# Two more waking passes, a later mean pass, and one product and one store for the second output bank

### Which function is being tuned?

```python
def reference(x, ...):                       # one layer, x is (1, 1024, 1024) float32
    h = _rmsnorm(x, norm_mix_g)
    a_val, a_gate, b_in = jnp.split(h @ w_in, [512, 1024], axis=-1)
    ya = _conformer_conv_mixer(a_val, a_gate, conv_a_w, conv_a_b, ln_a_g, ln_a_b)
    # GLU, causal convolution of 31 taps, LayerNorm over 512 channels, silu
    yb = _multiscale_pool_mixer(b_in, pool_w, pool_scale)
    # four groups of 128: window mean (2, 4, 8, 16) minus token, 128x128 map, scale
    x = x + jnp.concatenate([ya, yb], axis=-1) @ w_out
    gate, val = jnp.split(_rmsnorm(x, norm_ffn_g) @ w_up, 2, axis=-1)
    gate = _causal_dwconv(gate, conv_f_w, conv_f_b)          # 3 taps
    x = x + (jax.nn.silu(gate) * val) @ w_down               # 2816 channels
    return _rmsnorm(x, norm_final_g)
```

### What does the change do?

There are two more waking passes ahead of the input projection; the mean pass of the LayerNorm goes behind the last two tiles of `out_b(0)`; and bank 1 of the output is scaled by one operation over 512 columns and stored by one DMA.

```diff
-WARM_UP = (9, 6, 6)
+WARM_UP = (9, 6, 8)
...
-            for h in range(2):
-                first = BANK + h * HALF_BANK
-                sp.wait_ge(y1_ready, h + 1)
-                sp.dma_start(out[:, first:first + HALF_BANK], y[:, first:first + HALF_BANK]).then_inc(stored, 16)
-            sp.wait_ge(stored, 3 * 16)
+            sp.wait_ge(y1_ready, 1)
+            sp.dma_start(out[:, BANK:D], y[:, BANK:D]).then_inc(stored, 16)
+            sp.wait_ge(stored, 2 * 16)
...
-            for first in (BANK, BANK + HALF_BANK):
-                nc.vector.scalar_tensor_tensor(y[:, first:first + HALF_BANK],
-                                               bank[DOWN_BANK[1]][:, first - BANK:first - BANK + HALF_BANK],
-                                               fin_rstd[:, 0:1], fin_g[:, first:first + HALF_BANK],
-                                               ALU.mult, ALU.mult).then_inc(y1_ready, 1)
+            nc.vector.scalar_tensor_tensor(y[:, BANK:D], bank[DOWN_BANK[1]][:, :], fin_rstd[:, 0:1],
+                                           fin_g[:, BANK:D], ALU.mult, ALU.mult).then_inc(y1_ready, 1)
...
             out_b(0, range(KT - 2))
             group_map(1)
+            out_b(0, range(KT - 2, KT))
             pe.wait_ge(made, 3)
             pe.wait_ge(b_copied, CT)
             pe.wait_ge(conv_added, 2)
             channel_mean(LN_MEAN_BANK).then_inc(ln_mean_done, 1)
-            out_b(0, range(KT - 2, KT))
             out_b(1, range(KT - 2))
```

### Where does the old version spend its time?

How to read it: one execution, slowest core, us unless ns; L and a number is a source line. 1 busy time by engine, 2 the same in 40 slices (tenths; PEclk the granted TensorE clock), 3 DMA queues, 4 the chain that set the end, 5 groups by cost and what they waited for, 6 DMA issues and landing times.

```text
span 165.5 us, 3032 instructions; the slowest of 8 cores (162.7 to 165.5 us)
## 1 busy us (share of the span) xinstructions
PE 156.5 (95%) x1162; PEld 148.9 (90%) x1162; DVE 122.5 (74%) x176; ACT 99.5 (60%) x177; POOL 25.2 (15%) x38
## 2 busy tenths in 40 slices
PE   7949999999999999999999999999999999999970
PEld 7939999997999999989898999989899999989850
DVE  0661389998728497988888797978887897876882
ACT  4330698995397795829283737548283646856531
POOL 3000597899500000000000000000000000000000
PEclk9996999999999999999999999999999999999999
DMA  5999999999999999999999999999999999600003
GB/s 176 219 289 319 333 337 329 340 354 309 349 317 337 349 321 331 349 335 337 339 325 327 352 339 341 339 337 345 323 343 345 325 343 339 227 19 0 0 0 127
DMA packets 7501, 47.40 MB, mean 286 GB/s; under 512 B 960, under 2 KB 1344, under 8 KB 1984
## 3 DMA queue, kind: packets, MB, share of 16 engines
q1 hardware_dynamic: 7200, 46.95, 85.4%
q10 hardware_dynamic: 288, 0.27, 0.5%
HBM read 46.69 MB, written 0.52 MB: 285 GB/s over the span
## 4 chain that ended last, share of the span: by engine, by line
PE 90%; DMA 6%; ACT 1%; SPq 0%; issue 0%; DVE 0%; DVEq 0%; ACTq 0%
PE bank L924 36%; PE bank L918 24%; PE bank L821 16%; PE bank L863 9%; DMA ring<-units 6%; PE bank L981 2%; PE bank L950 1%; PE bank L853 1%; PE bank L1005 1%; PE bank L857 0%; SPq L323 0%; ACT xn L541 0%; DVE y L787 0%; DVEq L96 0%; ACT fin_std L545 0%
## 5 line engine op out<-in xcount | busy, mean ns | idle before, releaser
L659 DVE TENSOR_TENSOR w_lo<-ring,w_hi 128x2048 fp32r<-128x2048 f32 x18 | 41.0, 2290 | 2.9 <-ACT w_hi L412 2.8
L412 ACT ACTIVATE w_hi<-ring 128x2048 fp32r<-128x2048 f32 x22 | 41.8, 1901 | 0.0
L918 PE MATMUL bank<-xg,ring 128*128 128x130 f32 x352 | 41.1, 275 | 0.0
L918 PEld LDWEIGHTS bank<-xg,ring 128*128 128x128 f32 x352 | 40.3, 191 | 0.1
L522 ACT ACTIVATE taps<-gate,par 128x128 f32<-128x128 f32 x22 | 9.7, 488 | 25.4 <-DVE gate L734 25.4
L924 PE MATMUL bank<-w_hi,x_hi 128*128 128x256 f32 x88 | 24.9, 283 | 0.0
L924 PE MATMUL bank<-w_hi,x_lo 128*128 128x256 f32 x88 | 24.6, 280 | 0.0
L924 PE MATMUL bank<-w_lo,x_hi 128*128 128x256 f32 x88 | 24.6, 279 | 0.0
L821 PE MATMUL bank<-xn,ring 128*128 128x160 f32 (+3 forms) x160 | 21.0, 292 | 0.0
L821 PEld LDWEIGHTS bank<-xn,ring 128*128 128x128 f32 x160 | 20.8, 190 | 0.0
L368 POOL TENSOR_TENSOR prod<-u,par 128x780 f32<-128x780 f32 (+2 forms) x12 | 16.7, 1424 | 17.4 <-DVE u L583 15.9
(11 more groups left out here) (100 smaller groups left out, 177.2 us busy)
## 6 DMA issues: line engine op xcount, KB each, us to landing
ring<-units SPq DMA_DIRECT2D x43, 1024.0 KB, 23.2
x<-x_t SPq DMA_DIRECT2D x2, 320.0 KB, 3.1
fin_g<-final_g SPq DMA_DIRECT2D x1, 512.0 KB, 20.7
pw<-pool_w SPq DMA_DIRECT2D x1, 256.0 KB, 23.1
out<-y SPq DMA_DIRECT2D x2, 128.0 KB, 2.2
out<-y ACTq DMA_DIRECT2D x1, 256.0 KB, 2.1
par<-table SPq DMA_DIRECT2D x1, 155.0 KB, 12.3
par<-table ACTq DMA_DIRECT2D x1, 4.0 KB, 3.0
```

The costliest lines, as they stand in the source:

```text
L412: nc.scalar.activation(w_hi[:, s % SPLIT, :], ring[:, n % RING, :], ACT.Copy).then_inc(unit_hi, 1)
L659: nc.vector.tensor_tensor(w_lo[:, s % SPLIT, :], ring[:, n % RING, :], w_hi[:, s % SPLIT, :].bitcast(F32), ALU.subtract).then_inc(value_lo ...
L918: mm = nc.tensor.matmul(pair_of(FGATE_BANK[i % 2], N1)[:, t, :], w[:, t, k, :], x1g[:, k, :], start=k == 0, stop=k == KT - 1)
```

### How fast was the old version?

| what | value |
|---|---|
| time, median of 3 runs | 165.32 us (165.28 to 166.06) |
| the profiled execution's own time, and its span | 167.28 us, 165.5 us |
| spans of cores 0 to 7 | 165.5, 163.5, 162.7, 164.0, 163.1, 164.0, 162.8, 163.2 us |
| busy on core 0: TensorE, VectorE, ScalarE, GpSimd | 156.5, 122.5, 99.5, 25.2 us |
| granted TensorE clock of core 0, 10 to 12, 12 to 14, 14 to 16 us | 0.91, 0.50, 0.74 |
| granted TensorE clock of cores 1 to 7 in the same stretches | 1.00 |
| VectorE, product of 128x512 from PSUM with the gain of the final norm, ahead of the two of bank 1 | 0.68 us |
| output stores, issue to landing, median | 2.2 us (SyncE), 2.1 us (ScalarE) |

### What did the forecast say?

The prediction took the kernel to be bound by TensorE, busy for 156.5 of 165.5 us. Its terms, +0.15 +0.1 -0.2 us, summed to nothing that shows: 165.3 us, range 164.7 to 166.0.

### Faster or slower?

Slower: a run takes 0.55% more time than it did.

The kernel became slower: 166.90 us median of 6 runs (166.56 to 167.08) against 165.89 us for the kernel before (165.28 to 166.25, 6 runs). The ratio is 1.0055 with a 95% interval of 1.0037 to 1.0073. The forecast was 165.3 us, 164.7 to 166.0.

The account below looks back on a forecast made before the run.

Parts of the forecast that it names:

- the two added waking passes: Ahead of the input projection: about 0.45 us of TensorE, free on core 0, paid on core 3; booked as +0.15 us.
- strongest way to slower: Cores as core 3 set the end, pay 0.45 us, mean pass costs 0.2 us, store no earlier: 166.0 us; slower 0.07.
- the tail: At the output's end: one product of 512 columns and a single store, issued near 162.43 instead of 162.60, priced -0.2 us.
- The mean pass: In the LayerNorm: two output tiles cover its 0.13 us wait, but it moves about 0.4 us later; 0 to +0.2 us.
- The hope that the passes spare a drop of the clock: On core 0, passes in the gap before the columns might spare the granted clock's drop to 0.50 between 12 and 14 us.

### Why was the prediction wrong?

The main cause of the measured outcome is the two added waking passes on a late core, that is, a core whose TensorE still runs its second group of passes at the lower clock. There nothing separates the passes from the input projection. In four of the six traces that hold such a core it is the slowest; in the other two it ended 0.02 us ahead of a core with late weights, and 1.5 us ahead of a core whose clock had dropped during the projection. Added alone, the two passes moved the executions from 165.5 us up, by the traces those with a late core, from a median of 165.97 to 166.46 us, and the traces show 1.79 us in place of 1.34 from the third group's start to the projection. With three more passes in the first group and all else as in the kernel after, no core of the trace was late and the median of 12 runs was 165.42 us, where the kernel after took 166.44 us in 12 runs on the same chip. The rest of the loss, about 0.25 us, is mostly the output, which starts to leave later.

The step that failed is the weight given to this term. The forecast had its size right, 0.45 us, and had seen the core on which it counts, but it took the slowest core to be "sometimes one and sometimes the other" and booked a third of it, +0.15 us. In the one trace at hand core 3, whose projection started right behind the passes, ended at 164.0 us, and core 5, which waited 1.49 us for its weights, did too, so the two looked equally likely. The forecast even named its strongest way to slower by cores like core 3, but gave a slower kernel a chance of 0.07. The two are not alike: in the seven later traces no core without a late clock started its projection after 10.9 us, and the starts at 11.1 to 11.5 us behind late weights did not come back, while a late core was in five of the seven. In 36 of 63 runs of the kernel before the time was 165.5 us or more. Every trace with a late core comes from an execution of 165.6 us or more (one of these held the dropped clock besides), and both without one from an execution of 165.42 us or less.

The second step that failed is the tail, with the wrong sign. The forecast priced the merged product and store at -0.2 us by the time of the last issue. By its own figures that was 0.1 us at most, from 162.60 to the 162.49 us at which ScalarE's store stays. The issues do end earlier, 1.37 us behind the start of the last reciprocal in place of 1.53. But the output's transfer is one stream of 0.52 MB of some 1.6 us, and the tail goes by when it begins. Two products released the first half of VectorE's bank after 256 columns; one product releases the whole bank after 512. The first packet left 1.80 us behind the last reciprocal's start in place of 1.54, and the tail grew from 4.03 to 4.25 us. With the single product kept and the two small stores put back it was 4.36 us. On core 1 after the change 0.79 us pass between the issue of SyncE's store and its first packet, and 0.49 us between the last packet and the last increment of the semaphore; over the eight cores it is 0.79 to 0.85 us and 0.34 to 0.74 us, so of the time in which the packet records show nothing moving, the wait ahead of the first byte is the larger part. The Trainium skill's page "DMA: Bandwidth & Descriptors", in the section "Anatomy of one DMA", puts most of the fixed 2 us of a DMA into the confirmation of the last byte. That section is about transfers issued by GpSimd; for these stores, issued by SyncE and ScalarE, the measurement decides.

The mean pass came out as priced, 0 to +0.2 us: its own wait went, a wait of 0.33 us ahead of the group-2 map came, and the stage grew by 0.04 us (3.46 to 3.50). With six passes kept, the later mean pass and the merged output together raised the executions with and without a late core by 0.27 and 0.25 us.

The hope that the passes spare a drop of the clock was rightly left out of the sum, and the drop was rightly taken as rare. The drop to 0.50 seen on core 0 before is in none of the later traces, with four, six or eight passes in the third group, and in none of the 32 later executions of the kernel before from 165.5 us up did the slowest core's mean granted clock fall below 0.996 (0.989 on that core 0). With four passes it fell to 0.981 in one execution of ten, so fewer passes may bring the drop out.

The parts add up to 0.76 us on executions with a late core (0.49 and 0.27), and the first comparison measured 1.0 us between the medians. The remaining quarter fits the draw: 2 of 6 runs of before had fallen below 165.5 us, and none of 6 after. The forecast's base is a draw too: it started from three runs with a median of 165.32 us, and all six have 165.89 us, so 0.6 of the 1.6 us between forecast and measurement come from the base. Measured again, with 12 runs beside 22 of the kernel before, the ratio was 1.0028 (0.9993 to 1.0062). That both parts cost time is shown by the stages; the exact 0.55% is not.

### What carries over to other kernels?

Where the time is that of the slowest of several cores, look for the core whose stages would bound the kernel in most executions, and price each added instruction on that core; a mean over the cores books costs away that the metric pays in full. Waking passes are cheap while TensorE waits for something else and cost their whole length behind the last thing it waits for, so place them ahead of the first wait at the lower clock and not ahead of the first real work. Here three passes placed so took the kernel after from 166.44 to 165.42 us, which is level with the kernel before (ratio 1.0000, 0.9977 to 1.0022). When an output leaves in one stream, hand it its first piece early: merging two scalings and stores saves issues but moves the first byte back.

### What did the runs show of the hardware?

The late cores sort themselves by one wait. In the seven traces with nine passes in the first group (56 cores), 18 cores ran their first mean-square pass in 1.36 us or more, so at the lower clock (0.71 to 0.78 us at the higher). Nine of them had waited 0.56 to 0.93 us ahead of it, and on all nine the second group took 2.5 to 2.8 us. The other nine had waited 0.24 us or less, and on them it took 1.54 to 1.92 us. Cores that had reached the higher clock by then took 1.50 us, also behind waits of over 1 us. So among the cores still at the lower clock in that pass the wait tells the late ones apart. A wait of this length is not enough by itself: on four further cores the nine passes took the full 4.21 us and the wait was 0.57 to 0.81 us, and yet the first mean-square pass took 0.78 us and the second group 1.50 us, so that the clock had risen by the end of the wait. Whether the wait itself delays the rise is not shown; with twelve passes and no wait no core of the trace was late. The column of the granted clock does not show this start: it reads 1.00 from the first instruction on, although nine passes took 4.21 us, and the durations have to be read. The Trainium skill's page "TensorE: Matmul & The Clock Gate", Part 1, says that the throttled state is the default, that activity releases it, and that the number of slow matmuls differs from run to run; the traces agree and show a difference between the cores of one execution too (2.76 us and 1.50 us for the same six passes).

The two stores of the output, issued by SyncE and ScalarE 0.03 us apart, did not start together: on core 1 after the change their first packets left 0.33 us apart (160.79 and 161.12 us). ScalarE's store was issued 1.01 us behind the start of the reciprocal on this core in both kernels, yet its first packet left 0.87 us after the issue before and 1.09 us after the change. SyncE's first store had been issued 0.30 us ahead of it before, and 0.03 us after; why that moves ScalarE's packet is not shown.
